# A two-layer trunk of four token mixers: branch C in other buffers and in pieces between later units, attention weighed one item behind its scores, two output units in turns

### What does this kernel compute?

```python
xn = rmsnorm(h, norm_mix[l])
(aq, ak, av, bq, bk, bv, cx, cg, dq, dk, dv, dz, dbeta, da) = split_in_proj(xn @ w_in[l])
o_a = diff_attention(...)   # 4 heads, 2 softmaxes each, w = p0 - lam * p1, then rmsnorm
o_b = moba_attention(...)   # here one block: plain causal attention, 4 heads
o_c = rglru_mixer(...)      # conv4, r, i = sigmoid(group products); a = exp(-8 r softplus(-lam))
                            # u = sqrt(1 - a*a) * i * xc; scan h = a*h + u; h * gelu(cg)
o_d = gated_deltanet_mixer(...)
y_br = jnp.einsum('bsnw,nwd->bsnd', branches, w_branch[l])
gates = jax.nn.sigmoid(jnp.einsum('bsd,dne->bsne', xn, w_gate[l]) + b_gate[l])
h = h + jnp.sum(gates * y_br, axis=2) @ w_out[l]
xn = rmsnorm(h, norm_ffn[l])
h = h + (swiglu(...) if l % 2 == 0 else moe_swiglu(...))
```

### What was edited?

1. Branch C works in other buffers: its convolution and gates lie in `gates` and `oT_c`, the rest in the part of `work_c` that B's q, k and v use, so that ScalarE waits for `c_out_ready` at unit 18 (was 12). Its steps are cut in pieces: `c_gates` in slot 8, `c_gelu_arg` 9 and 10, `c_gated` and `c_gelu_tanh` 11, `c_decay` 12 to 15, `c_gelu` 29, `c_coef` 31 and 32, `c_sqrt` 33, `c_scan` 34 to 36.
2. Branch D: `ba` from slot 20 to 26, both last silus in slot 24, `d_tok` 0 in 25 with the squares of q, `d_sq` with those of k in 26 behind `ba`, `d_tok` 1 in 27, `d_unit` in 28, `d_back` in 30; what follows it stands two slots later up to `d_o` (57).
3. Attention: VectorE does `scores(i)` and then `weigh(i - 1)`. A's odd items score into banks 2 and 3, even ones into 5 and 6; B's items alternate between 5 and 6; scores wait for the taking of item i - 2. `attn` 0 and 1 stand in slots 58 and 59, `d_oT` in slot 60 with banks 4 and 7, and `attn` 2 waits on TensorE for both its copies (`oD_ready`).
4. Output: half 0 of units 48 and 49, then half 1 of both.

```diff
-    chain = [("d_tok", 0), wait, ("d_tok", 1), wait, ("d_back", 0), ("d_cum", 0), wait, ("d_kk", 0)]
+    chain = [("d_silu", 2), ("d_tok", 0), ("d_sq", 0), ("d_tok", 1), ("d_unit", 0), wait, ("d_back", 0),
+             ("d_cum", 0), wait, ("d_kk", 0)]
...
-    chain += [("d_v0", 0), ("d_s", 0), ("d_ks", 0), ("d_v1", 0), ("d_o", 0), wait, wait, ("d_oT", 0)]
+    chain += [("d_v0", 0), ("d_s", 0), ("d_ks", 0), ("d_v1", 0), ("d_o", 0)]
...
+    attn.insert(2, [("d_oT", 0)])
...
-    put(10, ("c_gates", 0), ("c_decay", 0), ("c_coef", 0), ("c_scan", 0))
-    put(8, ("c_gelu_arg", 0), ("c_gelu_tanh", 0), ("c_gelu", 0))
+    put(8, ("c_gates", 0), ("c_gelu_arg", 0), ("c_gelu_arg", 1), ("c_gated", 0))
+    put(11, ("c_gelu_tanh", 0), *[("c_decay", m) for m in range(NB)])
...
+    put(2 * U_A, ("d_silu", 1))
+    put(2 * U_A + 2, ("ba", 0))
+    put(2 * U_A + 5, ("c_gelu", 0))
+    put(2 * U_A + 7, ("c_coef", 0), ("c_coef", 1), ("c_sqrt", 0), ("c_scan", 0), ("c_scan", 1), ("c_scan", 2))
...
-        c_xc, c_r, c_i, c_a, c_t, c_g = (work_c[:, i, :, :] for i in range(6))
+        c_xc, c_r, c_i = gates[:, 0:4, :], gates[:, 4:8, :], oT_c[:, :, :]
+        c_a, c_t, c_g = (work_c[:, i, :, :] for i in (3, 4, 5))
...
+        def score_bank(i):
+
+            return (5, 2)[i % 2] if i < 8 else 5 + i % 2
...
-                            pe.wait_ge(S["at_s_taken"], i)
+                        elif i >= 2:
+                            pe.wait_ge(S["at_s_taken"], i - 1)
...
+                    for f in range(2):
+                        out_half(*((f, j) if j < 2 else (j, f)))
...
-                            act.wait_ge(S["half_done"], half - 3)
+                            act.wait_ge(S["half_done"], half - (2 if half == 2 * U_OUT + 5 else 3))
...
-                        if u == U_A:
+                        if u == U_B:
                             act.wait_ge(S["c_out_ready"], 1)
...
+                    if i < ATTN:
+                        scores(i)
+                    if 1 <= i <= ATTN:
+                        weigh(i - 1)
```

More of the change, by code:

```diff
@@ L312, in hybrid_trunk @@
         a_scale_row = cols(P)
-        mx, nmx, sums, rec, rec2 = (cols(2) for _ in range(5))
+        mx, nmx, sums = ([cols(2) for _ in range(2)] for _ in range(3))
+        rec, rec2 = cols(2), cols(2)
         rec_b = cols(4)
@@ L747, in attn @@
                                 rows = slice(64 * c, 64 * c + 64)
-                                last = pe.matmul(psum[5 + c][:, 0:kw],
+                                last = pe.matmul(psum[bank + c][:, 0:kw],
                                                  aq[rows, hd, qt * P:(qt + 1) * P], ak[rows, hd, 0:kw],
@@ L751, in attn @@
                         else:
-                            last = pe.matmul(psum[6][:, 0:kw], bq[:, hd, qt * P:(qt + 1) * P], bk[:, hd, 0:kw],
+                            last = pe.matmul(psum[bank][:, 0:kw], bq[:, hd, qt * P:(qt + 1) * P], bk[:, hd, 0:kw],
                                              start=True, stop=True)
@@ L787, in branch, with out_half @@
                     last.then_inc(S["half_done"], 1)
-                def project_out(j):
+                def out_half(j, kh):
                     u = U_OUT + j
                     w = unit(u, KD)
-                    if j >= 2:
+                    if kh == 0 and j >= 2:
                         pe.wait_ge(S["f_out_taken"], j - 1)
-                    else:
+                    elif kh == 0:
                         pe.wait_ge(S["br_taken"], BRANCHES * 4 - 1 + j)
[L797 to L807, removed]
-                                                     stop=(kh == 1 and i == 2 and k == KD - 1), skip_group_check=True)
-                        last.then_inc(S["half_done"], 1)
@@ new lines, in out_half @@
+                    pe.wait_ge(S["unit_hi"], 2 * u + kh + 1)
+                    for i, (a, b) in enumerate(((0, 0), (0, 1), (1, 0))):
+                        if a:
+                            pe.wait_ge(S["unit_lo"], 2 * u + kh + 1)
+                        for t in range(TT):
+                            for k in range(4 * kh, 4 * kh + 4):
+                                pe.wait_ge(S["acc_lo_ready" if b else "acc_hi_ready"], k // 2 + 1)
+                                last = pe.matmul(psum[j % 2][:, t * UC:(t + 1) * UC],
+                                                 acc_parts[k // 2][b][:, k % 2, t * P:(t + 1) * P], w[a][:, k, :],
+                                                 start=(kh == 0 and i == 0 and t == 0 and k == 0),
+                                                 stop=(kh == 1 and i == 2 and k == KD - 1), skip_group_check=True)
@@ L810, in project_out @@
+                    last.then_inc(S["half_done"], 1)
+                def project_out(j):
+                    for f in range(2):
+                        out_half(*((f, j) if j < 2 else (j, f)))
                     if layer:
```

147 lines of the change are left out of this document (86 added, 61 removed).

### What did one profiled run look like?

How to read it: one execution, slowest core, us unless ns; L and a number is a source line. 1 busy time by engine, 2 the same in 40 slices (tenths; PEclk the granted TensorE clock), 3 DMA queues, 4 the chain that set the end, 5 groups by cost and what they waited for, 6 DMA issues and landing times.

```text
span 1954.7 us, 34464 instructions
## 1 busy us (share of the span) xinstructions
PE 1830.0 (94%) x13336; PEld 1704.2 (87%) x13336; DVE 1533.6 (78%) x1912; ACT 1174.1 (60%) x1408; POOL 43.0 (2%) x35
## 2 busy tenths in 40 slices
PE   7889989989998889999998989999999999999997
PEld 7889979989998889988998879988888888988885
DVE  7875576855556886467768989899999999999996
ACT  4634456334443543445546766687888878887874
POOL 0010100000000010000000000000000000000000
PEclk9899999989999989999998999999999999999999
DMA  6336334555543335433575989899999999999994
GB/s 244 130 108 201 107 128 142 162 216 181 184 169 107 120 130 161 157 114 114 179 269 222 390 329 365 335 384 388 410 398 413 407 412 411 394 421 393 412 395 186
DMA packets 104902, 507.69 MB, mean 260 GB/s; under 512 B 16080, under 2 KB 32720, under 8 KB 57552
## 3 DMA queue, kind: packets, MB, share of 16 engines
q1 hardware_dynamic: 97392, 502.54, 67.1%
q10 hardware_dynamic: 7392, 3.54, 0.7%
HBM read 502.63 MB, written 3.41 MB: 259 GB/s over the span
## 4 chain that ended last, share of the span: by engine, by line
PE 32%; DVE 14%; issue 5%; ACT 1%; DVEq 0%; POOL 0%; POOLq 0%; ACTq 0%
PE banks_all L2067 15%; DVE wm_lo L2373 9%; PE banks_all L2112 5%; PE banks_all L2082 3%; PE banks_all L2097 2%; PE banks_all L2030 2%; PE banks_all L805 1%; PE banks_all L549 1%; PE banks_all L2042 1%; PE banks_all L784 1%; DVE w_lo L1148 1%; DVE acts L2385 1%; DVE work_c L1453 0%; DVE hm L2402 0%; DVE work_c L1455 0%
## 5 line engine op out<-in xcount | busy, mean ns | idle before, releaser
L2373 DVE TENSOR_TENSOR wm_lo<-ring,wm_hi 128x2048 fp32r<-128x2048 f32 x322 | 729.7, 2285 | 4.0 <-ACT wm_hi L2174 3.7
L2174 ACT ACTIVATE wm_hi<-ring 128x2048 fp32r<-128x2048 f32 x322 | 604.8, 1910 | 10.8 <-DMA ring<-moe_units 8.1
L1148 DVE TENSOR_TENSOR w_lo<-raw,w_hi 128x1024 fp32r<-128x1024 f32 x208 | 257.3, 1249 | 123.1 <-ACT w_hi L838 121.5
L2067 PE MATMUL banks_all<-wm_hi,xm 128*128 128x256 f32 x2016 | 291.9, 291 | 21.7 <-DVE xm L2357 21.7
L2067 PEld LDWEIGHTS banks_all<-wm_hi,xm 128*128 128x128 f32 x2016 | 268.1, 195 | 42.8 <-ACT wm_hi L2174 16.4
L838 ACT ACTIVATE w_hi<-raw 128x1024 fp32r<-128x1024 f32 x208 | 216.6, 1055 | 108.7 <-PE banks_all L784 35.0
L2067 PE MATMUL banks_all<-wm_lo,xm 128*128 128x256 f32 x1792 | 258.5, 288 | 11.1 <-DVE wm_lo L2373 10.8
L2067 PEld LDWEIGHTS banks_all<-wm_lo,xm 128*128 128x128 f32 x1792 | 234.8, 195 | 16.2 <-DVE wm_lo L2373 15.5
L549 PE MATMUL banks_all<-x_hi,w_hi 128*128 128x256 f32 x1088 | 164.1, 295 | 8.6 <-ACT w_hi L838 7.6
L549 PE MATMUL banks_all<-x_hi,w_lo 128*128 128x256 f32 x1088 | 154.1, 285 | 8.3 <-DVE w_lo L1148 8.3
L549 PE MATMUL banks_all<-x_lo,w_hi 128*128 128x256 f32 x1088 | 156.2, 287 | 1.2 <-DVE x_lo L423 1.2
(11 more groups left out here) (374 smaller groups left out, 2362.8 us busy)
## 6 DMA issues: line engine op xcount, KB each, us to landing
ring<-moe_units SPq DMA_DIRECT2D x336, 1024.0 KB, 8.1
raw<-mix_units SPq DMA_DIRECT2D x208, 512.0 KB, 3.9
work_c<-dense_units SPq DMA_DIRECT2D x16, 1024.0 KB, 4.8
raw<-dense_units SPq DMA_DIRECT2D x12, 1024.0 KB, 4.8
dcv<-dense_units SPq DMA_DIRECT2D x5, 1024.0 KB, 4.7
h<-x SPq DMA_DIRECT2D x2, 512.0 KB, 4.2
gates<-cdiag SPq DMA_DIRECT2D x2, 512.0 KB, 8.2
flat_u<-work_e ACTq DMA_DIRECT2D x2, 512.0 KB
```

Of the source, the lines that this page charges most:

```text
L1148: o.run(dve.tensor_tensor(w_lo[pair_of(u)][cut], raw[u % MIX_SLOTS][cut], w_hi[pair_of(u)][cut].bitcast(F32), ALU.subtract), S["unit_lo"])
L2067: last = pe.matmul(out, x_st[a][:, k, :], w[b][:, k, :], start=(j == 0 and k == 0), stop=(j == len(products) - 1 and k == KD - 1))
L2174: act.activation(pair_at(p, place)[0], slot_at(place), ACT.Copy).then_inc(S["unit_hi"], 1)
L2373: dve.tensor_tensor(b, slot_at(place), a.bitcast(F32), ALU.subtract).then_inc(S["unit_lo"], 1)
```

### How long did it take before?

| | |
|---|---|
| median of 3 runs | 1956.44 us (1955.36 to 1957.03) |
| the profiled execution | 1956.59 us |
| its span, first to last instruction | 1954.7 us |
| granted TensorE clock, mean | 0.973 |
| TensorE busy | 1830.0 us, 94% |
| VectorE busy | 1533.6 us, 78% |
| ScalarE busy | 1174.1 us, 60% |
| GpSimd busy | 43.0 us, 2% |

### What was expected?

TensorE sets the pace, losing 19.6 us per layer in front to waits and withheld clock. Front -22, attention +3, output -4 give -23 us from 1956.4: 1933, own range 1925 to 1941, with rivals 1917 to 1946.

### Faster or slower?

Run time went down by 1.1%.

The changed kernel takes 1934.64 us (median of 4 runs, 1933.02 to 1936.89), the kernel before, run beside it, 1956.74 us (1955.36 to 1957.24): ratio 0.989, 95% interval 0.9874 to 0.9905. That is 22.1 us less; 1933 was forecast. The profiled execution of the changed kernel is its slowest, 1936.89 us, with a span of 1935.0 us, 19.7 less than before.

A forecast was written before the change was run, and what follows sets the result against it.

The forecast's parts named there:

- The waits forecast at 4.35 and 4.1 us: Front, layers 0 and 1: TensorE's new waits before branch C's gate products for the convolution's last tap.
- The part's lower bound of 7 us: Front: least saving per layer, if waits for low parts stay (4.2 us) and the slow spell is 2.7 us.
- The start: Attention: item 0's transposes begin 22.3 us after d_o, as before, with four halves between instead of six: 5.8 us lost.
- A pair of items: Attention, branch A: 9.25 us per pair, since VectorE's low part needs ScalarE's high part behind the exp; 0.5 us gained.
- That spell is covered: VectorE is the later one for the next items.: Attention's start: slow TensorE rows behind the wait of about 7 us cost nothing, because VectorE finishes later.
- The wait for the last branch's bank: Output units: a 1.5 us wait for the last branch's bank replaces the 2.42 us wait.
- The step that took two thirds of the slow rows for its doing: Output units: smaller waits remove two thirds of a slow spell of up to 1.7 us: 1.1 of 2 us per layer.
- -22 + 3 - 4: Both layers together: front saves 22 us, attention loses 3, output units save 4; -23 us in all.
- Attention runs free: Attention: if ScalarE's queue did not hold the low parts, 10 us more saved per layer: 1913 us; chance 0.10.
- The front gives little: Front: the gates' wait comes, ba makes d_back late, half of the 11 us stays: 1944 us; chance 0.12.
- slower: Attention: scoring, exp and weighing act as one chain, 5.7 us a slot, +35 us: 1968 us; chance 0.04.
- the difference that the prediction drew between 3.9 us with slow rows and 2.45 without: Transposes: eight took 1.94 us after a 3.9 us wait, 1.09 after 2.45; used to price the gates' slow spell, 1.7 us.

The follow-up runs named there:

- slot 9: Branch C's gate products placed ahead of half 9 instead of half 8, against the changed kernel: 1923.61 us, ratio 0.9840 to the kernel before.

### Why the prediction held, and where a step did not

*The front.* Right in its sum, and nearly in its terms. The waits forecast at 4.35 and 4.1 us were 3.57 and 4.05; layer 0's was shorter because half 8 came 1.4 us later, behind slow rows at the start that were not forecast. `d_back` was to wait 0.3 us and did not wait. The slow rows behind the gates were 1.65 us in this profile against 1.7; that is partly luck, as the same program had 3.0 in its second profile (42.30 to 48.57). The saving, 11.5 and 10.6 us against 11, is what makes the kernel faster; the sum's other terms nearly cancel. The experiments tested only the gates' place in this part. That the old waits went because branch C and branch D were moved is read from the traces, where none of them is left; no run undoes either move alone. The part's lower bound of 7 us is mis-added: 4.2 us more of waits and 1.0 more of slow rows leave 5.8 of the 11; the forecast doesn't use it.

*Attention.* The start was forecast at 22.3 us after `d_o`, it was 252.44 - 230.06 = 22.4; the wait at 7, it was 7.07. A pair of items was forecast at 9.25 us; the waits at 267.48, 276.84 and 285.93 are 9.36 and 9.09 us apart. The experiment with the high part ahead of the exp shows the cause of both to be right. What failed is one sentence, "That spell is covered: VectorE is the later one for the next items." It isn't: the half behind the wait took 2.3 us too long in layer 0 and 2.1 in layer 1 (851.25 to 856.25), and VectorE waited for TensorE there, 1.24 us. The two together are 4.4 us, against 3.8 by which the part's loss of 6.8 us exceeds the 3 forecast; by size they account for it, though no run takes the slow rows away by themselves.

*Output.* The wait for the last branch's bank was forecast at 1.5 us and is 1.21 (at 383.92 in layer 0), so 1.2 us per layer is what the order of the halves gives. The step that took two thirds of the slow rows for its doing was wrong as a cause: they also stayed away when the old order and its 2.42 us wait came back.

*The sum.* -22 + 3 - 4 against -22.1 + 6.8 - 5.4 in the profile, with +1.0 us in the parts that were not forecast. So the closeness of 1933 to 1934.6 owes something to luck: two terms were missed in opposite directions, one of them by the clock of a single profile, and 3 us of the output's 5.4 are such slow rows.

*The rivals.* "Attention runs free" was priced at 10 us per layer on the condition that ScalarE's queue doesn't hold the low parts. Putting the high part first made that condition true for most items and gave 8.0 and 8.4 us, with 4.13 us of the start's wait left where the rival had 1.4; with the gates moved and the copies first as well the kernel takes 1901 us. *The front gives little* did not come, as the front saved 22 us, nor did *slower*, which needed 5.7 us for each slot of attention: two slots together take 9.1 to 9.4.

What stays open: why one wait of 1.8 to 2.5 us has slow rows behind it and another has none (below), what each of the moves of branches C and D gives alone, and where the 0.9 us behind layer 1's output comes from.

### What carries over to other kernels?

When an engine feeds two chains, its long wait belongs behind the short job that others need: here the high part for three halves later stood behind an exp that had to wait, and one change of order, with no work removed, was worth 16 us. A step that is moved ahead must be checked against its own last operand; the gate products stood two halves too early, which cost 12 to 13 us. Price a wait of TensorE with the rows behind it too, but compare more than one profile before a gain is booked to the clock.

### What did the runs show of the hardware, beside what was expected?

TensorE's granted clock falls to its lower level, 1.2 of 2.4 GHz, behind a wait and comes back within a few rows; eight matmuls of 256 columns then take 1.91 to 2.07 us against 1.12. It did so in every profile behind the waits of 2.80 to 7.09 us at attention's start, where the next half took 3.9 to 5.3 us in place of 3.0, and behind those of 3.57 to 4.28 us ahead of the gate products, which then took 1.5 to 3.2 us more; it never did at the gates behind 0.69 and 1.25. Between these it goes both ways, also within one profile. In the kernel before the wait of 1.81 us ahead of an item's scores has full-clock rows behind it in layer 0 (308.39, 1.30 us for eight), and rows at the low clock in layer 1:

```profile
914.65 0.99 PE L752 MATMUL banks_all<-work_c 128*128 128x256 f32 x2 [1.81 <-DVE sm L1406]
915.09 2.27 PE L549 MATMUL banks_all<-x_hi,w_hi 128*128 128x256 f32 x8
```

The eight transposes of D's output wait 2.45 us and take 1.09 us in the earlier trace rows; in the kernel with attention as before, after the same wait, TensorE's row is

```profile
241.06 1.95 PE L716 MATMUL banks_all<-con,gates 128*128 128x128 f32 x8 [2.45 <-DVE gates L1428]
```

So the difference that the prediction drew between 3.9 us with slow rows and 2.45 without rested on layer 0 of one profile. In layer 1 of the same profile the clock falls shortly behind that wait: the half from 853.04 takes 4.5 us in place of 3.0. The expectation for slot 9 overlooked the same rows when it said that waits of 1.2 to 2.45 us had none behind them so far. The 2.42 us of the output units go both ways too: slow in the earlier trace rows, not slow in the run with the units in turn. The 32 narrow instructions of `ba` were followed by slow rows each time they stood alone, without any idle time of TensorE, and in three of four places where wide ones stood between them.
